# Gate slabs of two mixing layers by seven half-block products, on one core of Trainium2

**Trace summary.** How to read it: one execution, slowest core, us unless ns; L and a number is a source line. 1 busy time by engine, 2 the same in 40 slices (tenths; PEclk the granted TensorE clock), 3 DMA queues, 4 the chain that set the end, 5 groups by cost and what they waited for, 6 DMA issues and landing times.

```text
span 3006.9 us, 49161 instructions
## 1 busy us (share of the span) xinstructions
PE 2977.1 (99%) x17179; PEld 2584.9 (86%) x17179; DVE 1657.6 (55%) x2214; ACT 1048.0 (35%) x1846; POOL 2075.4 (69%) x1583
## 2 busy tenths in 40 slices
PE   7999999999999999999999999999999999999999
PEld 5878978888889988887889998899888878899987
DVE  5753365889178742364347662577523652477631
ACT  4362153121146620232017650366301320166600
POOL 3614575888778887654777887788876546778874
PEclk9999999999999999999999999999999999999999
DMA  5202262322333333331223333333334313333332
GB/s 222 88 29 63 73 236 71 99 98 80 96 99 103 112 89 107 116 106 64 90 98 99 104 97 96 100 107 102 95 96 136 99 56 98 98 99 98 107 90 83
DMA packets 323100, 300.60 MB, mean 100 GB/s; under 512 B 6652, under 2 KB 316924, under 8 KB 319264
## 3 DMA queue, kind: packets, MB, share of 16 engines
q1 hardware_dynamic: 319056, 290.55, 30.5%
q10 hardware_dynamic: 3920, 8.36, 1.0%
HBM read 292.60 MB, written 2.10 MB: 98 GB/s over the span
## 4 chain that ended last, share of the span: by engine, by line
PE 96%; DVE 1%; DMA 1%; ACT 1%; issue 1%; SPq 0%; DVEq 0%; ACTq 0%
PE pm L2641 16%; PE pm L2643 16%; PE pm L2642 16%; PE pm L2770 8%; PE pm L2771 8%; PE pm L2772 8%; PE pa L2641 2%; PE pa L2643 2%; PE pa L2642 2%; PE pm L2720 1%; PE pm L2721 1%; PE pm L2722 1%; PE pm L3041 1%; DMA modraw<-in_w_mod 1%; PE pm L2671 1%; PE pa L3084 1%
## 5 line engine op out<-in xcount | busy, mean ns | idle before, releaser
L776 POOL TENSOR_TENSOR wlo<-raw,whi 128x512 fp32r<-128x512 f32 (+1 forms) x784 | 977.2, 1278 | 16.4
L772 POOL TENSOR_SCALAR whi<-raw 128x2048 fp32r<-128x2048 f32 (+1 forms) x196 | 336.5, 1717 | 699.8 <-PE pm L2643 326.5
L2641 PE MATMUL pm<-hh,whi 128*128 128x512 f32 x1064 | 421.2, 396 | 2.2 <-DVE sil L2408 2.2
L2643 PE MATMUL pm<-hh,wlo 128*128 128x512 f32 x1064 | 414.3, 389 | 0.0
L2642 PE MATMUL pm<-hl,whi 128*128 128x512 f32 x1064 | 414.3, 389 | 0.0
L794 POOL TENSOR_TENSOR wlo<-raw,whi 128x512 fp32r<-128x512 f32 x216 | 288.2, 1335 | 58.6 <-ACT whi L1445 41.1
L2770 PE MATMUL pm<-tsets,whi 128*128 128x256 f32 x1152 | 326.0, 283 | 0.0
L2771 PE MATMUL pm<-tsets,whi 128*128 128x256 f32 x1152 | 326.0, 283 | 0.0
L2772 PE MATMUL pm<-tsets,wlo 128*128 128x256 f32 x1152 | 326.0, 283 | 0.0
L2641 PE MATMUL pm<-uh,whi 128*128 128x512 f32 x836 | 325.4, 389 | 0.0
L2642 PE MATMUL pm<-ul,whi 128*128 128x512 f32 x836 | 325.2, 389 | 0.0
(11 more groups left out here) (549 smaller groups left out, 6755.0 us busy)
## 6 DMA issues: line engine op xcount, KB each, us to landing
raw<-in_w_ffn SPq DMA_DIRECT2D x88, 1024.0 KB, 5.3
raw<-in_w_in SPq DMA_DIRECT2D x61, 1024.0 KB, 5.1
raw<-in_w_ffn SPq DMA_DIRECT2D x64, 704.0 KB, 4.6
raw<-in_w_up SPq DMA_DIRECT2D x22, 1024.0 KB, 5.1
raw<-in_w_out SPq DMA_DIRECT2D x12, 1024.0 KB, 5.1
raw<-in_w_down SPq DMA_DIRECT2D x16, 704.0 KB, 4.6
modbuf<-in_w_mod SPq DMA_DIRECT2D x10, 1024.0 KB, 5.6
modraw<-in_w_mod SPq DMA_DIRECT2D x8, 1024.0 KB, 19.7
```

The lines of the kernel that those rows point to most:

```text
L772: nc.gpsimd.tensor_scalar(h, r, 1.0, 1.0, ALU.mult, ALU.mult).then_inc(hi_done, 1)
L776: last = nc.gpsimd.tensor_tensor(o[:, c], r[:, c], h[:, c].bitcast(F32), ALU.subtract)
L2641: nc.tensor.matmul(out, wh, ah, start=start, stop=False)
L2643: return nc.tensor.matmul(out, wl, ah, start=False, stop=stop)
```

**Starting point.**

| | before |
|---|---|
| median of three runs | 3008.77 us |
| profiled execution: time / span | 3008.7 / 3006.9 us |
| TensorE busy (matmul) | 2977.1 us, 99% |
| GpSimd busy | 2075.4 us, 69% |
| VectorE busy | 1657.6 us, 55% |
| ScalarE busy | 1048.0 us, 35% |
| chain that ended last | PE 96%, VectorE 1%, DMA 1%, ScalarE 1%, issue 1% |
| granted clock of TensorE | 0.999 |

**Reference program.**

```python
for l in range(DEPTH_2):
    x = x + swiglu_half(rmsnorm(x, g_ffn1[l]), w1_ffn1[l], w3_ffn1[l], w2_ffn1[l])
    h = rmsnorm(x, g_mix[l])
    proj = h @ w_in[l]
    q_sb, k_sb, v_sb, q_r, k_r, v_r, g_r, u_p, gate = jnp.split(proj, split_points, axis=-1)
    ...
    gates = jax.nn.sigmoid(gate.astype(jnp.float32)).reshape(B, S, N_BRANCHES, D)
    merged = (gates[:, :, 0] * (y_sb @ w_branch_sb[l].astype(jnp.float32))
              + gates[:, :, 1] * (y_ret @ w_branch_ret[l].astype(jnp.float32))
              + gates[:, :, 2] * (y_pool @ w_branch_pool[l].astype(jnp.float32)))
    x = x + merged.astype(x.dtype) @ w_out[l]
    x = x + swiglu_half(rmsnorm(x, g_ffn2[l]), w1_ffn2[l], w3_ffn2[l], w2_ffn2[l])
```

**Modification.** The nine gate slabs of steps 1 to 3 of each mixing layer (18 in all) are multiplied by seven half-block products. The sums of activation quarters for them are made in the place of `x`: `x` is copied to device memory at the start of the layer, scaled in place by ScalarE in the first attention head, turned into four sums by VectorE after the second head, and loaded back during the third step, before the output slabs add to it. The high parts of the four sums go to free tiles and to quarters of `hh` and `hl` that no later product reads, the rests in place of the sums. The branch slab is split in four pieces, each as its quarter of the buffer comes free, with its rows in another order; the third branch part of step 0 goes to `pm[0]`, where it went to the banks `pa[2]` and `pa[3]`, which now hold weight sums. ScalarE's and VectorE's loops over the steps are unrolled. The helpers of the seven products are taken out of the feed-forward function and shared.

```diff
+MIX_SEVEN, M_ACT, M_DVE = 9, KD + 4, 8
...
+        x_at = (base[0] + 63) // 64 * 64
         x = place("x", [P, KD, T], F32)
+        xr = place("xr", [P, KD, T], F32R, x_at)
...
+        def set_part(of, e):
+
+            k, t = lows[e]
+            return of[:, KD // 2 * k:KD // 2 * k + KD // 2, HALF_T * t:HALF_T * t + HALF_T]
+
+        def set_high(e):
+
+            return {X_T1: set_high1[:], X_T3: set_high3[:], X_T2: hh[:, 0:KD // 2, HALF_T:T], X_T4: hl[:, 0:KD // 2, HALF_T:T]}[e]
...
+                    if i == 2:
+                        sp.wait_ge(sq_done, 8 * (NORMS1 + 3 * l + 1) + KD)
+                        sp.dma_start(io["x_kept"], x[:].rearrange("p k t -> p (k t)")).then_inc(x_moved, 16)
...
-                    for k0, n, name in ((0, 2, "sb"), (2, 4, "ret"), (6, 2, "pool")):
+                    for k0, n, name in ((6, 2, "sb"), (0, 4, "ret"), (4, 2, "pool")):
...
+                    if j == 0:
+                        sp.wait_ge(slab_used, s0 + 25)
+                        for k in range(0, KD, KD // 2):
+                            sp.dma_start(x[:, k:k + KD // 2, :].rearrange("p k t -> p (k t)"), io["x_kept"][:, T * k:T * (k + KD // 2)]).then_inc(x_moved, 16)
...
+            def split_branches(loaded, g, l, j):
+
+                pool.wait_ge(raw_loaded[1], 16 * loaded)
+                r, h, o = (a[1][:].rearrange("p k n -> p (k n)") for a in (raw, whi, wlo))
+                n0 = pieces_before(2 * l) + 4 + 8 * (j - 1)
+                for n, c in enumerate((3, 0, 1, 2)):
+                    c = slice(2 * SLAB * c, 2 * SLAB * c + 2 * SLAB)
+                    if n in (1, 2):
+                        pool.wait_ge(op_used, product_used(2 * l, g, 4 + n))
+                    if n == 3:
+                        pool.wait_ge(slab_used, mix_slab(l) + 13 + 4 * j)
+                    pool.sem_inc(tick, 1)
+                    nc.gpsimd.tensor_scalar(h[:, c], r[:, c], 1.0, 1.0, ALU.mult, ALU.mult).then_inc(first_split, 1)
+                    pool.wait_ge(first_split, n0 + 2 * n + 1)
+                    pool.sem_inc(tick, 1)
+                    nc.gpsimd.tensor_tensor(o[:, c], r[:, c], h[:, c].bitcast(F32), ALU.subtract).then_inc(first_split, 1)
+                pool.wait_ge(first_split, n0 + 8)
+                pool.sem_inc(hi_done, 1)
+                pool.sem_inc(split_done, 1)
...
+                pool.wait_ge(gr_step, 3 * (2 * l + 1) + 3)
+                with pool.Fori(1, 4) as j:
+                    seven_split(0, n0 + 1 + 2 * j, mix_seventh(l, 3 * j - 3), mix_work)
+                    seven_split(1, n1 + 1 + 4 * j, mix_seventh(l, 3 * j - 2), mix_work)
+                    seven_split(0, n0 + 2 + 2 * j, mix_seventh(l, 3 * j - 1), mix_work)
+                    split_branches(n1 + 4 + 4 * j, mix_seventh(l, 3 * j - 1), l, j)
...
+                        act.wait_ge(x_moved, 48 * l + 16)
+                        act.wait_ge(hl_done, 8 * n)
+                        for k in range(KD):
+                            nc.scalar.activation(x[:, k, :], x[:, k, :], ACT.Copy, scale=col[:, GAINS["mix"] + KD * l + k:GAINS["mix"] + KD * l + k + 1]).then_inc(x_act, 1)
...
+                def set_round(e):
+
+                    act.wait_ge(x_dve, X_DVE * (2 * l + 1) + M_DVE * l + e + 1)
+                    nc.scalar.activation(set_high(e), set_part(x, e), ACT.Copy).then_inc(x_act, 1)
+
+                def opening(j):
+
+                    prepare_first(0, 3 * j - 3, n0 + 1 + 2 * j)
+                    if j > 1:
+                        gate_of(j - 1, 2)
+                    prepare_second(0, 3 * j - 3)
+                    prepare_third(0, 3 * j - 3)
+                    prepare_fourth(0, 3 * j - 3)
+                    act.wait_ge(slab_used, s0 + 10 + 4 * j)
+                    prepare_fifth(0, 3 * j - 3)
+                    prepare_last(0, 3 * j - 3)
+
+                def gate_of(j, g):
+
+                    act.wait_ge(pm_free[g % 2], r[g % 2] + g // 2 + 1 + 3 * j)
+                    gate(g)
+
                 for g in range(3):
                     act.wait_ge(pm_free[1], u0 + FILL_USE + 7 + g + 1)
                     gate(g)
-                r = [u0 + n_ for n_ in BRANCH_USE]
-                with act.Fori(1, 4) as j:
+                    if g == 1:
+                        set_round(X_T1)
+                        act.wait_ge(ret_y, RET_HEADS * (l + 1))
+                        set_round(X_T3)
+                act.wait_ge(slab_used, s0 + 13)
+                set_round(X_T2)
+                set_round(X_T4)
+                act.wait_ge(gr_step, 3 * (2 * l + 1) + 3)
+                opening(1)
+                for j in range(1, 4):
                     for g in range(3):
-                        act.wait_ge(pm_free[g % 2], r[g % 2] + g // 2 + 1 + 3 * j)
-                        gate(g)
+                        m = 3 * j - 3 + g
+                        if g < 2:
+                            prepare_first(1 - g, m + 1, (n1 + 1 + 4 * j, n0 + 2 + 2 * j)[g])
+                        keep_first(g % 2, m)
+                        if g < 2:
+                            prepare_second(1 - g, m + 1)
+                        if g:
+                            gate_of(j, g - 1)
+                        keep_second(g % 2, m)
+                        if g < 2:
+                            prepare_third(1 - g, m + 1)
+                            prepare_fourth(1 - g, m + 1)
+                            prepare_fifth(1 - g, m + 1)
+                        keep_third(g % 2, m)
+                        if g < 2:
+                            prepare_last(1 - g, m + 1)
+                    if j < 3:
+                        opening(j + 1)
+                    else:
+                        gate_of(j, 2)
...
+                def set_sums():
+
+                    q11, q12, q22, q21 = (set_part(x, e) for e in (X_T1, X_T3, X_T2, X_T4))
+                    v.wait_ge(x_act, xa + KD)
+                    nc.vector.tensor_tensor(q11, q12, q11, ALU.subtract).then_inc(x_dve, 1)
+                    v.wait_ge(x_dve, xd + 1)
+                    nc.vector.tensor_tensor(q12, q22, q12, ALU.subtract).then_inc(x_dve, 1)
+                    v.wait_ge(x_dve, xd + 2)
+                    nc.vector.tensor_tensor(q22, q22, q11, ALU.subtract).then_inc(x_dve, 1)
+                    v.wait_ge(x_dve, xd + 3)
+                    nc.vector.tensor_tensor(q21, q21, q22, ALU.subtract).then_inc(x_dve, 1)
+
+                def set_rest(e):
+
+                    v.wait_ge(x_act, xa + KD + e + 1)
+                    nc.vector.tensor_tensor(set_part(xr, e), set_part(x, e), set_high(e).bitcast(F32), ALU.subtract).then_inc(x_dve, 1)
...
+                    if h == 1:
+                        set_sums()
...
+                def merge_parts(j):
+
+                    p, done = (0, BRANCH_FIRST) if j == 0 else (1, [r[0] + 3 + 3 * j, r[1] + 2 + 3 * j])
+
+                    def first():
+                        v.wait_ge(mg_done, 1 + 4 * l + j)
+                        v.wait_ge(gate_done, g0 + 1 + 3 * j)
+                        v.wait_ge(branch_out, b0 + 1 + 2 * j)
+                        nc.vector.tensor_tensor(mg[:], gates[:, 0], pm[p][:], ALU.mult).then_inc(pm_free[p], 1)
+
+                    def second():
+                        v.wait_ge(gate_done, g0 + 2 + 3 * j)
+                        v.wait_ge(branch_out, b0 + 2 + 2 * j)
+                        nc.vector.tensor_tensor(mt[:], gates[:, 1], pm[1 - p][:], ALU.mult).then_inc(pm_free[1 - p], 1)
+                        v.wait_ge(pm_free[1], done[1])
+                        v.wait_ge(pm_free[0], done[0])
+                        nc.vector.tensor_tensor(mg[:], mg[:], mt[:], ALU.add).then_inc(mix_sum, 1)
+
+                    def third():
+                        v.wait_ge(mix_sum, m0 + 1 + 3 * j)
+                        v.wait_ge(gate_done, g0 + 3 + 3 * j)
+                        v.wait_ge(slab_used, s0 + 14 + 4 * j)
                         nc.vector.tensor_tensor(mt[:], gates[:, 2], pm[p][:], ALU.mult).then_inc(pm_free[p], 1)
+
+                    def last():
                         v.wait_ge(pm_free[p], done[p] + 1)
...
+                        nc.vector.tensor_tensor(mg[:], mg[:], mt[:], ALU.add).then_inc(mix_sum, 1)
+                        v.wait_ge(mix_sum, m0 + 2 + 3 * j)
+                        nc.vector.tensor_copy(mg_h[:, 2 * j:2 * j + 2, :], mg[:]).then_inc(mix_sum, 1)
+                        v.wait_ge(mix_sum, m0 + 3 + 3 * j)
+                        nc.vector.tensor_tensor(mg_l[:, 2 * j:2 * j + 2, :], mg[:], mg_h[:, 2 * j:2 * j + 2, :].bitcast(F32), ALU.subtract).then_inc(mg_done, 1)
+                    return first, second, third, last
...
+                def merged_beside(j):
+
+                    first, second, third, last = merge_parts(j)
+                    first()
+                    if j == 0:
+                        set_rest(X_T2)
+                    if j < 3:
+                        mixed_sums(0, 3 * j)
+                        low3(3 * j)
```

(221 more changed lines are left out.)

163 lines of the change are left out of this document (40 added, 123 removed).

**After the run.** New time over old: 1.0064, so slower.

The changed kernel takes 3027.85 us (median of four runs), the kernel before 3008.19 us: a ratio of 1.0064, 95% interval 1.0047 to 1.0082.

A forecast was written before the change was run, and what follows sets the result against it. TensorE was taken to bound the changed stretch. Saving 14.4 us, less 5.4 and 1.8 us of waits and 1 us for scaling and sums, gives 6.2 us off 3008.8 us: about 3002.5 us, range 2996 to 3009 us.

The forecast's parts named there:

- the allowance of 1 us: Attention stage: scaling x and making the four sums there was to cost 1 us in all.
- The gain of 14.4 us from the gate slabs: Gate steps: eighteen slabs by seven half-block products, 10.08 instead of 10.88 us each, save at most 14.4 us.
- 7.2 us were to be lost to new waits: Gate steps: TensorE's new waits, 5.4 us after step 0 in two layers and 1.8 us between steps.
- strongest rival: Attention heads: scalings and sums, about 5 us each, delay TensorE 5 us or more per layer, 3012 us; slower 0.08.
- forecast 2.7 us: End of step 0, each layer: TensorE waits about 2.7 us for pm[0], held by the third branch part.
- forecast 0.45 us: From one step to the next: the last of seven products waits 0.45 us for VectorE, four times.

**Why the prediction was wrong.**

**The main cause.** The change makes four sums of activation quarters on VectorE after the second attention head, in both mixing layers, ahead of the third head's masking. By the traces that costs 18.3 us (9.0 and 9.3 us in the two layers). Two runs bear it out: with the sums, the copies and the scaling of `x` added to the otherwise unchanged kernel it took 3026.9 us against 3007.4 us; with the sums moved into idle time of VectorE, and everything else of the change kept, the changed kernel took 3010.6 us.

**The step that failed** is the allowance of 1 us "for scaling x and making the sums inside the attention stage". It measured 18.3 us. The gain of 14.4 us from the gate slabs, of which 7.2 us were to be lost to new waits, was lost in full besides. The prediction had named this place as its strongest rival (the scalings and sums, about 5 us each, inside heads, 3012 us), and put the chance of slower at 0.08. Three things make it so dear:
- VectorE works through its instructions in order, and the third head's chain (mask, softplus, rest) had 1.06 us of idle time in front, not the 5 us that the sums were to take; its masking now starts at 1306.42 us, as the last sum ends. The longer gaps of VectorE in these heads lie elsewhere, ahead of the second eviction of each head (10.28, 3.84, 2.59 and 4.91 us in the first layer before the change).
- The sums took 8.6 us instead of the 4.9 us that four passes of 1.22 us make, because GpSimd split a weight slab at the same time: 1.98 to 2.20 us each, against 1.21 to 1.23 us in a place where GpSimd was idle. The kernel before showed both prices, 1.22 us for the merge's gate multiply and 2.11 us for the merge's last pass. Both are passes of 128 by 1024; the first reads one input from PSUM, the second has both in SBUF, and it runs beside GpSimd's passes for the rests (1496.12 to 1503.44 us).
- TensorE, idle for 6.3 us, restarts at half its clock (granted 0.50 from 1316 to 1320 us). Of the 9.0 us of the first layer 6.7 us are two waits (6.27 and 0.38 us), and about 2.3 us, what is left, go to the lower clock; of the 9.3 us of the second, 6.27 us are wait and 3.0 us clock (granted 0.51 from 2389.5 to 2396 us, where half of 6 us is lost). The Trainium skill, in "TensorE: Matmul & The Clock Gate" (Part 1), gives the array's two clocks as 1.2 and 2.4 GHz; the granted 0.50 and 1.00 of these stretches agree. The prediction counted waits at their length only.

**The gain was sized rightly, and lost in the same stage.** A gate slab by seven products takes 10.08 us against 10.88 us, as predicted; 18 of them save 14.4 us. From the start of step 0's branches to the start of the first output slab, the first layer takes 141.4 us before (13 slabs of 10.88 us) and 141.2 us after (1403.38 to 1544.58 us), where four branch slabs and nine gate slabs without new waits would make 134.2 us. The 7.0 us lost are:
- 3.7 us from the end of step 0's branches to the first gate slab, a wait of 3.5 us with the restart (forecast 2.7 us): `pm[0]` is freed only by VectorE's third gate multiply, which stands in VectorE's order behind all four rests of the activation sums, two of them at 2.0 us each. The prediction had counted one of these rests, at 1.22 us.
- 1.6 us at the first output slab (a wait that the prediction left out), of which 1.4 us are the wait. GpSimd used to split that slab from 1526.76 us, 10.5 us ahead of its first product; it now has to finish the last branch slab first, whose quarters of the buffer come free one by one during the gate slab, and starts at 1536.54 us, 8.0 us ahead.
- 0.8 us in each of the two steps that follow another seven-product step: 0.5 us of it is the wait of the last product for VectorE's merge (forecast 0.45 us), the rest lies in small gaps.
- 0.1 us in step 1, where nothing waits long.

In the second layer the wait of 3.5 us is followed by the lower clock as well (granted 0.66 from 2490 to 2495 us), and the stage ends 1.3 us worse than before. With the sums moved into idle time the same waits were there, the clock fell behind the one of 3.5 us in the second layer again (granted 0.58 from 2475 to 2480 us), and nothing was left of the 14.4 us: the ratio to the kernel before was 1.0009 (1.0000 to 1.0019). That these waits and the clock behind them are what eats the gain is read from the traces; no run took one of them away.

**Ruled out:** the scaling on ScalarE, the 2 MB store and load, and the preparation of seven weight operands. All of them run in the kernel with only the sums moved, which takes 3010.6 us; so they aren't what the 18.3 us come from.

**Left open:** how the loss goes with the length of the delay; it was measured at two points only. With two of the four sums left in front of the head the time stayed at 3026.7 us: the wait for the head fell from 6.3 to 1.6 us, but the late VectorE met GpSimd's next split, its next three passes took 5.8 instead of 2.1 us, and TensorE waited 3.9 us for the eviction behind them and lost clock again. The attention stage so lost 16.0 us instead of 18.3, and the gate stage, with more of it at the lower clock, took the difference back. Whether the three waits of the gate stage can be taken away, and the 14.4 us be had, was not tried.

**What to carry to other kernels.**

Work put on an engine that is 55% busy isn't free: read the idle time ahead of the very instruction that it will stand in front of, and what waits for that instruction. Price a VectorE pass with both inputs in SBUF at its duration beside GpSimd's work where GpSimd will be working, and add to a long wait of TensorE the stretch at the lower clock behind it (here 2.3 and 3.0 us behind waits of 6.3 us). When a saving of 0.8 us a slab is spread over a stage, each new wait of the same stage has to be counted before the sum: here four waits of 0.5 to 3.5 us in the first layer, with the gaps around them, took 7.0 us from nine savings of 0.8 us.

**What the runs showed of the hardware.**

VectorE and GpSimd slow each other down when both work on SBUF tensors: a subtraction of 128 by 1024 with both inputs in SBUF took 1.22 us alone and 2.20 us beside a split, and GpSimd's four passes beside the sums took 8.84 us instead of 5.04 us. While both ran, one pass of each took 2.2 us, where the two alone take 1.22 and 1.26 us, 2.48 us one behind the other: they ran side by side for little of their length. The Trainium skill says in "SBUF — State Buffer" (Who interferes with whom) that a VectorE instruction with two SBUF inputs contends with a GpSimd instruction that reads SBUF; the traces agree.

A wait of 6.3 us of TensorE was followed by the lower clock in both layers, one of 3.9 us (after another of 1.6 us) too, and one of 3.5 us in the second layer (granted 0.66 from 2490 to 2495 us) but not in the first (1.00 from 1415 to 1425 us); with two of the sums left in place that wait was followed by it in both layers (0.78 from 1415 to 1420 us, 0.50 from 2490 to 2495 us). The same wait can thus cost more in one place, or one execution, than in another.
